# Two blocks with a chunked scan: the new state's product and the next chunk's segments are moved into the step of the outputs

### Which function is being tuned?

```python
seg = a_cs[..., :, None] - a_cs[..., None, :]
decay = jnp.exp(jnp.where(causal, seg, -jnp.inf))
cb = jnp.einsum("bclgn,bcsgn->bcgls", cm, bm)
y_diag = jnp.einsum("bcgls,bcgrls,bcsgrp->bclgrp", cb, decay, xdt)
states = jnp.einsum("bclgn,bcgrl,bclgrp->bcgrpn", bm, decay_states, xdt)
...
def step(h, inp):
    s, d = inp
    return h * d[..., None, None] + s, h
...
y_off = jnp.einsum("bclgn,bcgrpn,bcgrl->bclgrp", cm, h_in, jnp.exp(a_cs))
```

### Which lines change?

In TensorE's list of steps the segments of chunks 1 to 3 stand in steps 10, 17 and 24 in place of 11, 18 and 25 (chunk 0 stays in step 4), and the new state's product of chunk `i` in step `10 + 7 * i` in place of `9 + 7 * i`. Within such a step the order is: the state's product of chunk `i`, its outputs, the segments of chunk `i + 1`. In VectorE's list the addition of the new state stands in step `11 + 7 * i` in place of `10 + 7 * i`, ahead of `summed`.

```diff
@@ scan_steps (TensorE)
                 for i in range(NT):
-                    if o == 4 + 7 * i:
+                    if o == (4, 10, 17, 24)[i]:
                         segments(4 * g + i)
                     if o == 6 + 7 * i:
                         products(g, i)
                     if o == 8 + 7 * i:
                         old_state(g, i)
-                    if o == 9 + 7 * i and i < 3:
+                    if o == 10 + 7 * i and i < 3:
                         state(g, i)
                     if o == 10 + 7 * i:
                         outputs(g, i)
@@ scan_lo (VectorE)
                     if o == 7 + 7 * i:
                         decayed(g, i)
-                    if o == 10 + 7 * i and i < 3:
+                    if o == 11 + 7 * i and i < 3:
                         next_state(g, i)
                     if o == 11 + 7 * i:
                         summed(g, i)
```

### Where does the old version spend its time?

One profiled execution on the slowest core, in us unless ns is written; L12 is line 12 of the kernel. 1 busy time (PEld: TensorE's weight loads), 2 busy tenths in 40 slices (PEclk: granted clock), 3 DMA queues, 4 the chain that ended last, 5 costly groups with the idle time before them and its releaser, 6 DMA issues.

```text
span 2401.5 us, 36512 instructions
## 1 busy us (share of the span) xinstructions
PE 2334.1 (97%) x14802; PEld 1988.0 (83%) x14802; DVE 1399.4 (58%) x2365; ACT 952.4 (40%) x1705; POOL 435.8 (18%) x371
## 2 busy tenths in 40 slices
PE   7899999999999999999999999999999999999999
PEld 5678888888877777656989897988989878888788
DVE  3775665454346776887746456466566445555443
ACT  4331211211134444445636344454545334445432
POOL 0210000000125444503000000244343410000000
PEclk9999999999999999999999999999999999999999
DMA  9837777787761111112646452122222221121223
GB/s 322 217 101 214 207 211 206 217 224 190 194 162 41 36 52 37 36 35 66 189 137 180 135 156 88 54 71 63 61 71 72 69 73 54 54 71 53 88 88 114
DMA packets 298386, 282.78 MB, mean 118 GB/s; under 512 B 10104, under 2 KB 276787, under 8 KB 297836
## 3 DMA queue, kind: packets, MB, share of 16 engines
q1 hardware_dynamic: 281392, 233.66, 32.0%
q0 software_dynamic: 13568, 46.21, 8.5%
q10 hardware_dynamic: 3260, 0.58, 0.1%
HBM read 276.13 MB, written 52.43 MB: 137 GB/s over the span
## 4 chain that ended last, share of the span: by engine, by line
PE 59%; DVE 4%; ACT 2%; issue 1%; POOL 1%; DMA 0%; SPq 0%; DVEq 0%; ACTq 0%; POOLq 0%
PE two L1061 6%; PE bank L1651 5%; PE bank L1460 5%; PE two L756 4%; PE bank L1456 3%; PE bank L1437 3%; PE two L1391 3%; PE bank L1632 2%; PE bank L1157 2%; PE two L1262 2%; PE bank L1288 2%; PE bank L1061 2%; PE two L1671 2%; PE bank L756 1%; PE bank L1127 1%; PE bank L1139 1%
## 5 line engine op out<-in xcount | busy, mean ns | idle before, releaser
L2801 DVE TENSOR_TENSOR wL<-ring,wH 128x512 fp32r<-128x512 f32 x224 | 182.0, 828 | 148.7 <-ACT wH L1953 148.6
L1944 ACT ACTIVATE wH<-ring 128x2048 fp32r<-128x2048 f32 (+1 forms) x60 | 111.1, 1851 | 221.2 <-PE bank L761 69.3
L2784 DVE TENSOR_TENSOR wL<-ring,wH 128x2048 fp32r<-128x2048 f32 (+1 forms) x60 | 134.3, 2238 | 69.9 <-ACT wH L1944 69.7
L1953 ACT ACTIVATE wH<-ring 128x512 fp32r<-128x512 f32 x224 | 133.7, 623 | 41.5 <-PE bank L1437 20.5
L2099 ACT ACTIVATE gateS<-two 128x512 f32<-128x512 f32 x22 | 13.2, 598 | 263.9 <-PE bank L761 133.7
L1460 PE MATMUL bank<-unH,wH 128*128 128x272 f32 (+1 forms) x368 | 111.6, 303 | 3.9 <-ACT cin L2297 2.1
L2790 DVE TENSOR_TENSOR wL<-ring,wH 128x512 fp32r<-128x512 f32 x140 | 94.6, 689 | 34.5 <-ACT wH L1963 33.2
L2894 DVE SCALAR_TENSOR_TENSOR xT<-two,ada,xT 128x512 f32<-128x512 f32 (+1 forms) x48 | 30.6, 679 | 140.4 <-PE two L761 38.5
L3529 POOL DMA_DIRECT2D wsums<-in_ffn_w_in x48 | 37.0, 771 | 391.7 <-PE bank L761 263.4
L1460 PE MATMUL bank<-unH,wL 128*128 128x272 f32 (+1 forms) x368 | 104.7, 285 | 0.0
L1460 PE MATMUL bank<-unL,wH 128*128 128x272 f32 (+1 forms) x368 | 104.7, 285 | 0.0
(11 more groups left out here) (749 smaller groups left out, 7880.8 us busy)
## 6 DMA issues: line engine op xcount, KB each, us to landing
ring<-in_w_in SPq DMA_DIRECT2D x40, 1024.0 KB, 5.2
wsums<-in_ffn_w_in POOLq DMA_DIRECT2D x48, 704.0 KB, 6.0
ring<-in_w_ada SPq DMA_DIRECT2D x32, 1024.0 KB, 7.2
ring<-in_ffn_w_in SPq DMA_DIRECT2D x48, 512.0 KB, 5.3
ring<-wsums SPq DMA_DIRECT2D x80, 256.0 KB, 3.4
ring<-in_ffn_w_out SPq DMA_DIRECT2D x16, 1024.0 KB, 5.1
ring<-in_ffn_w_in SPq DMA_DIRECT2D x60, 256.0 KB, 3.4
early<-in_w_ada SPq DMA_DIRECT2D x12, 1024.0 KB, 12.2
```

What stands on the lines that cost most here:

```text
L1944: nc.scalar.activation(hi, raw, ACT.Copy).then_inc(w_hi, 1)
L1953: nc.scalar.activation(hi[:, 2 * r:2 * r + 2, :], raw[:, 2 * r:2 * r + 2, :], ACT.Copy, scale=colA[:, c:c + 1] if SPLIT[n][0] == "ps" else ...
L2784: nc.vector.tensor_tensor(lo, raw, hi.bitcast(F32), ALU.subtract).then_inc(w_lo, 1)
L2801: nc.vector.tensor_tensor(lo, raw, hi.bitcast(F32), ALU.subtract).then_inc(q_lo, 1)
```

### What were the times without the change?

| | |
|---|---|
| time, median of 3 runs | 2408.27 us (2406.01 to 2411.8) |
| profiled execution | 2403.38 us, span 2401.5 us |
| TensorE busy over the span | 2334.1 us (97%) |
| VectorE, ScalarE, GpSimd busy | 58%, 40%, 18% |
| granted TensorE clock, mean | 0.996 |
| TensorE busy from 1545 to 1930 us | 373.8 of 385 us |
| ScalarE and VectorE busy there | 184.1 and 226.9 us |

### Faster or slower?

Change in run time: +0.79%.

The changed kernel took 2423.66 us (median of 5 runs, 2422.71 to 2426.53) beside 2408.84 us of the kernel before in the same comparison: 14.8 us more by the medians. The measured ratio is 1.0079 with a 95% interval of 1.0064 to 1.0094, which is 15 to 23 us and so somewhat more than the medians say (1.0062). It is slower, and the time lies above the whole range that was forecast. One of the 31 executions of the kernel before in the first set of experiments took 6707.37 us, in the slow state, and is not in the ratios.

The account below looks back on a forecast made before the run. TensorE was taken to bound the scan; 1.1 us of state's waits and about 1 us of fewer changes of kind, about 2 us off 2408.3, gave 2406.5 us, range 2401.5 to 2411.5 us.

Parts of the forecast that it names:

- TensorE is the bound, about 12 us of waits: Scan of the second block: TensorE bounds it, its listed waits between 1545 and 1930 us coming to about 12 us.
- The segments a burst sooner: ScalarE gets them sooner, most of its idle time is slack, I count nothing: ScalarE's 49.3 us idle before its exponentials: segments come a burst sooner, but most idle time is slack, so nothing counted.
- The evacuations behind the block bunch up: Outputs' step: the block grows to about 4.5 us and the evacuations behind it bunch up; no size given for the loss.
- The late state delays the chain, 2414 us: Later state delays GpSimd's chain, then VectorE: half a microsecond per 12 chunks, about 2414 us; slower by over 0.2%: chance 0.08.
- 24 changes of kind fewer, about 1 us: TensorE changes 24 times fewer between plain fp32 blocks and bursts: 0 to 2.4 us gained, about 1 us.
- The state's waits go, 1.1 us: State's products on TensorE: waits of 0.7 us for VectorE's masked product and 0.4 us for GpSimd vanish, gaining 1.1 us.

Follow-up runs that it names:

- the first set of experiments: Four runs made together against the kernel before (2405.50 us): segments alone 2417.48, state alone 2404.44, one convolution tap without the change 2400.29 and with it 2410.39 us.

### Why was the prediction wrong?

The main cause of the 14.8 us: the segments were put between the outputs' product and the next burst, and the sum of the outputs stands, in VectorE's in-order list, behind the eviction of exactly that burst. The segments take 1.7 us. The sum came 5.97 us after the start of the outputs' product before, 7.71 us with the segments alone moved, 8.34 us with both moves. All that hangs on it comes later in turn: GpSimd's gating, ScalarE's row norm (its waits for gated rows rose from 5.2 to 21.9 us), the weights and bank copies behind that norm in ScalarE's list, and then TensorE. With the segments alone moved the kernel took 2417.48 us against 2405.50 us, 12.0 us of the loss; with the state's product alone moved, 2404.44 us, nothing.

That TensorE's later waits follow this distance is seen by laying the kernels side by side, at the outputs of chunk 2, the third of four, in the second group, and TensorE's next wait for an input copy of the convolution. The distance less the wait is 6.96 us in both kernels that wait, and both others lie below that:

| kernel | outputs to sum, us | wait for the copy (cin) at L1456, us |
|---|---|---|
| before | 5.89 | none |
| state's product alone moved | 6.50 | none |
| segments alone moved | 7.72 | 0.76 |
| both | 8.32 | 1.36 |

```profile
1729.92 0.39 PE L1456 MATMUL bank<-wH,unH 128*128 128x256 f32 x1 [0.76 <-ACT cin L2297]
1724.99 0.39 PE L1456 MATMUL bank<-wH,unH 128*128 128x256 f32 x1 [1.36 <-ACT cin L2297]
```

The first line is the kernel with the segments alone moved, the second the full change. L1456 and L1460 are matmuls of the projections' bursts. In the trace of the full change the waits that came with the late sum add up to 8.5 us: 4.2 us at L1456, 3.0 us at L1460 in groups 1 and 2, and in the last group 1.3 us for VectorE's low rows. In that group the early segments also waited 1.9 us for GpSimd's decays. A second way in which the early segments cost time, 7.1 us more of waits at chunk 1, comes from the convolution and is taken up below. Some 5 us of waits that the kernel before had elsewhere went. With the segments of chunk 1 put back, where the convolution is hit, 10.3 of the 14.8 us remained.

The Trainium skill says the same of the lists ("TensorE: Matmul & The Clock Gate", the section on the array's architecture): ScalarE and VectorE take their queues strictly first in, first out. The trace agrees: VectorE stood idle for 5.90 us ahead of the eviction, the last 4.6 of them while the outputs' sum, behind it in the list, had its inputs ready.

Point by point:

- "TensorE is the bound, about 12 us of waits": right (11.1 us between 1545 and 1930 us, 12.2 us between 1515 and 1960). It was read as a ceiling on gains. It is no ceiling on losses: the waits rose to 25.1 us.
- "The segments a burst sooner: ScalarE gets them sooner, most of its idle time is slack, I count nothing": this is the step that failed. On an engine that is always busy, one block a burst sooner is one burst a block later. The prediction asked who reads the segments and put no price on who waits for the burst behind them. ScalarE did wait less for segments (49.3 to 39.2 us), which was worth nothing, and its slack turned into the wait for gated rows.
- "The evacuations behind the block bunch up": named, but left without a price. It is the convolution's share. The last burst of its first pair of tiles used to be followed by the segments, 1.7 us in which ScalarE copied and VectorE convolved. Now the next burst follows at once and waits 2.7 us for a bank in two of the groups, and 3.7 us for the masked product in the first. With three of the convolution's four taps left out, the latter is gone and the former are 1.0 us each. With the segments of chunk 1 alone put back the kernel still took 10.3 us more than before, so this share is about 4.5 us by the medians; in the traces the scan lost 9.5 in place of 17.1 us, which makes it 7.6 us, 3.4 of them clock. With the segments alone moved it is the larger part: these waits rose there by 6.7 us, those behind the late sum by some 4 us.
- "The late state delays the chain, 2414 us": the side was right, the mechanism not. The late product alone cost nothing. Only the 0.6 us by which its addition on VectorE holds up the sum counts, and only with the segments' delay on top: the reserve of 1.07 us (6.96 less 5.89) takes 0.6 us, and not 2.4.
- "24 changes of kind fewer, about 1 us": at most that. The three blocks merged take 0.02 to 0.08 us less than apart in the chunk looked at (12.72 less 9.92 us, against 2.72 to 2.78 us for the 12 burst records between them). If the others are like it, it is an estimated 0.2 to 1.0 us over 12 chunks, too little for the runs to show.
- "The state's waits go, 1.1 us": no. The wait for GpSimd's inputs is gone from the list, but that for the masked product rose from 0.7 to 3.7 us, because VectorE was late from its convolution: with one tap left it isn't in the list.

A smaller part is the clock. After its 3.7 us wait TensorE ran its next blocks at half pace, 1.2 in place of 2.4 GHz. Timeline of TensorE in the first group after the change, and two stretches (length, busy us of TensorE, its loads, VectorE, ScalarE, GpSimd, then the granted clock, the busy share of DMA and its GB/s):

```profile
1569.91 1.10 PE L1539 MATMUL bank<-gap,Brow 128*128 128x512 f32 x2 [3.69 <-DVE CBm L3278]
1571.08 3.24 PE L1549 MATMUL two<-xdt,Mt 128*128 128x64 f32 x16
1574.11 3.73 PE L1510 MATMUL two<-kt,lseg 128*128 128x128 f32 x16
```

```profile
1570.00:1580.00 10.00, 9.93 (x51) 9.10 (x52) 5.32 (x8) 4.52 (x7) 4.59 (x4) 0.66 0.31 98
1780.00:1790.00 10.00, 7.30 (x26) 5.82 (x26) 7.18 (x9) 3.56 (x5) 1.56 (x1) 0.83 0.00 0
```

The outputs and the segments took 3.24 and 3.73 us where they take 1.90 and 2.00 us at full clock. The mean clocks of the two stretches, 0.66 and 0.83 over 10 us each, stand for 3.4 and 1.7 us; the second fall came after one of the two 2.7 us waits for a bank, and after the other there was none. The kernel before had one such fall in its scan, at 1915 us (1.7 us), which this run didn't have. So the 17.1 us are 12.9 us of waits, 3.4 us of clock, and 0.8 us that neither list shows. With the segments of chunk 1 put back neither fall was in the trace, nor with those of chunks 1 and 3.

That a fall is the long wait's doing isn't shown. With the state's product alone moved TensorE waited only 0.81 and 0.59 us at the same place, and the clock fell there all the same, for 3.4 us:

```profile
1570.57 3.73 PE L1510 MATMUL two<-kt,lseg 128*128 128x128 f32 x16
```

With the segments of chunk 1 put back the same two waits were followed by no fall. So the 3.4 us may in part be chance. The loss as a whole isn't: on one chip the kernel before took 2408.3 to 2410.5 us in the six runs whose mean granted clock was 0.992, and the kernel with the segments alone moved 2417.2 to 2419.9 us in its five runs at 0.992.

What stays open: the shares of chunks 1, 3 and 2 are 4.5, 6.1 and 5.3 us by putting the segments back one after the other. These are differences of medians, and the intervals of the runs put them at some 4 to 6 us either way; the scans of the traces give 7.6, 4.7 and 5.0 us. That each counts is seen in the traces, their order isn't known. It wasn't tried to move the sum ahead of the eviction in VectorE's list, which would say whether the early segments are harmless without that order. The pair of kernels with one tap is 10.1 us apart in its medians and 6.0 us in its traces' scans, and this isn't explained further.

### What carries over to other kernels?

On an engine that is never idle, moving a block ahead of another delays the other by the block's length: price who waits for what is pushed back, before who gains from what comes sooner. Follow the pushed-back item through the in-order lists of the other engines, where work that is long ready can stand behind it; the distance from a product to its first reader, taken from the timeline, is the number to watch. Merging small blocks of one kind was worth 0.08 us at most where it was looked at, while the gaps between them had been the time in which the other engines caught up.

### What did the runs show of the hardware?

VectorE and GpSimd slowed each other. The mask product L3281 takes 1.23 us alone, and GpSimd's decays L3664 take 1.89 us alone. Side by side they took up to 2.60 and 2.88 us, in the kernel before as in the others. In the kernel where only chunk 2's segments and the state had moved, timelines of VectorE and of GpSimd:

```profile
1687.87 2.60 DVE L3281 TENSOR_TENSOR Mt<-Mt,CBm 128x1024 f32<-128x1024 f32 x1
```

```profile
1687.04 2.34 POOL L3664 TENSOR_TENSOR lseg<-adt,kt 128x1024 f32<-128x1024 f32 x1
```

The convolution's three passes likewise take 2.38 us alone and 4.37 us beside GpSimd. The Trainium skill says so ("SBUF — State Buffer", the section on who interferes with whom): a VectorE instruction with two inputs in SBUF contends with a GpSimd instruction that reads SBUF. The trace agrees, with 2.60 against 1.23 us; the mask product reads two such inputs.

Changing between plain fp32 products and the bursts' products cost TensorE 0.02 us or less a time: three blocks merged into one spare four changes, and 0.02 to 0.08 us were left for them.
